# The gate product of the per-layer embedding, with two column halves multiplied side by side in row halves of TensorE's array

## The chip, the cores and the metric

The kernel runs on one core of one Trainium2 chip. The metric is the device time of one execution in microseconds; three executions of the kernel before took 1945.46, 1945.97 and 1947.1 us, so the median is 1945.97 us. The clock of TensorE has two levels, 1.2 and 2.4 GHz; the profile shows which was granted.

## What is computed

The reference is a two-layer decoder trunk on 1024 positions of 1024 channels, in float32. Layer 0 mixes positions by pooling, layer 1 by sliding-window attention; each layer then has a SwiGLU and, last, the update that this case is about:

```
gate = jax.nn.sigmoid(rms_norm(h, ple_norm_g[i]) @ w_ple_gate[i])
h = h + (p[i] @ w_ple_proj[i]) * gate
```

Here `h` is 1024 x 1024, `w_ple_gate[i]` is 1024 x 1024, `p[i]` is 1024 x 256 and `w_ple_proj[i]` is 256 x 1024. The first line's product is the gate product. It is done twice, once in each layer.

## The kernel before, in words

Every float32 product that has to be accurate is done as three products of rounded numbers. Each operand is split into a high part (rounded by a write as float32r) and a low part (what the rounding left), and `product` (L311 to L316) adds high x high, high x low and low x high in the same PSUM bank. A float32r matmul streams 512 columns of the weights past a stationary block of 128 x 128 of the activations.

The positions are cut into 8 tiles of 128, called by a pair number `i` and a parity `p`. In the embedding stage (`ple`) of a layer, one tile goes through these steps:

- `turn` (L390): TensorE transposes the normed tile `xn` in eight 128 x 128 blocks into PSUM banks 0 and 1.
- L397 on ScalarE and L401 on VectorE split the transposed tile into `xt_hi` and `xt_lo`.
- The gate product in `ple_pe` (L1401): for each column half `c` of 512 columns, eight blocks `k` of the contraction, three matmuls each, so 24 matmuls into bank `2 + 2p + c`, 48 for the tile. Between the two column halves stands `turn` of the next tile (L1427), so that the next tile's split runs beside the second half.
- The projection product (L1428 to L1435): 12 matmuls into banks 6 and 7.
- The sigmoid on ScalarE (L1442), one for each column half, out of the gate's bank into `ple_sig`.
- The multiplication (L1453) and the addition to the residual `H` (L1458) on VectorE.

The first tile of a layer is written differently: it goes block by block as its weights arrive (L1410 to L1418), with both column halves in turn. The last tile has no `turn` between its halves, since nothing follows it in the stage.

Each engine runs its own instructions in the order in which the program lists them, and waits on semaphores where it needs another engine. A semaphore named `gate` tells ScalarE that a column half is finished, `sig` that its sigmoid is done, `prod` that VectorE has multiplied. Two pairs of banks (2, 3 and 4, 5) are used in turn by the tiles, so a tile's gate product waits only for the sigmoid of the tile two before it.

Two other places of the kernel are read for comparison. The attention scores (L1667) are plain float32 matmuls with 64 rows of contraction: four instructions for one step, alternately on rows 0 to 63 and rows 64 to 127 of the array and into two banks; each shows as two records in the trace. The attention transposes (L1746) and the product with V (L1796, 64 output columns) stand around them. The pooling product (L314 on `w_pool`) is a float32r matmul of 256 columns.

Of the kernel before, what the change touches and what calls it, by code (L numbers as in the profile page):

```python
# [32 lines left out]
TILES = SEQ // P  # L33
PAIRS = TILES // 2
KD = D // P
HALF = 512
# [55 lines left out]
def trunk(nc, I, out):  # L92
    ctx = ExitStack()
    with ctx:
        credited = []

        def sem(name):
            return ctx.enter_context(nc.semaphore(name))

        def sem_c(name):  # L100
            s = sem(name)
            credited.append(s)
            return s
# [3 lines left out]
        class Phase:  # L107
# [17 lines left out]
            def free(self, e, i):  # L125
                return free(self.base[e] + i)
# [99 lines left out]
        xt_hi, xt_lo = [DD["xt0_hi"], DD["xt1_hi"]], [DD["xt0_lo"], DD["xt1_lo"]]  # L226
# [13 lines left out]
        ps = ctx.enter_context(nc.psum_tensor("ps", [P, 8, HALF], F32))  # L240

        def banks(b, n=2):
            return ps[:, b:b + n, :].rearrange("p b c -> p (b c)")
# [13 lines left out]
        BASE, n = {}, 0  # L257
# [54 lines left out]
        def product(pe, out_, lhs, rhs, first, last):  # L312

            pe.matmul(out_, lhs[0], rhs[0], start=first, stop=False)  # L314
            pe.matmul(out_, lhs[0], rhs[1], start=False, stop=False)  # L315
            return pe.matmul(out_, lhs[1], rhs[0], start=False, stop=last)  # L316
# [59 lines left out]
        def t_banks_read(pe, s, i, p):  # L376

            pe.wait_ge(s["lo"][1 - p], s.done("lo", i) if p else s.free("lo", i))
# [6 lines left out]
        def turn(pe, s, i, p):  # L385

            pe.wait_ge(s["xn"][p], s.done("xn", i))
            t_banks_read(pe, s, i, p)
            for k in range(KD):
                last = pe.transpose(banks(0)[:, k * P:(k + 1) * P], xn[p][:, k * P:(k + 1) * P], ident[:, :])  # L390
            last.then_inc(s["turned"][p], 1)
# [991 lines left out]
        def of_tile(work, L):  # L1383
# [4 lines left out]
        w_pg = (Z["w_ple_gate_hi"], Z["w_ple_gate_lo"])  # L1388
# [4 lines left out]
        G = {  # L1393
            "gate": [sem_c(f"ple_gate_ready{c}") for c in range(2)],
            "proj": sem_c("ple_proj_ready0"),
            "sig": [sem_c(f"ple_sigmoid_done{c}") for c in range(2)],
            "prod": [sem_c(f"ple_gated{c}") for c in range(2)],
        }


        def ple_pe(pe, L, i, p):  # L1401
            g, s, t = G, S[f"ple{L}"], TILES * L + 2 * i + p
            pe.wait_ge(s["lo"][p], s.done("lo", i))
            first_tile = isinstance(i, int) and i == 0 and p == 0

            def gate(c, k):
                return product(pe, ps[:, 2 + 2 * p + c, :], [x[p][:, k, :] for x in (xt_hi, xt_lo)],
                               [x[:, k, c * HALF:(c + 1) * HALF] for x in w_pg], k == 0, k == KD - 1)

            if first_tile:  # L1410
                for k in range(KD):
                    pe.wait_ge(w_ready, BASE[f"ple{L}"] + k + 1)
                    for c in range(2):
                        last = gate(c, k)
                        if k == KD - 1:
                            last.then_inc(g["gate"][c], 1)
                    if k == KD // 2 - 1:
                        turn(pe, s, 0, 1)  # L1418
            else:
                for c in range(2):  # L1420
                    if not isinstance(i, int) or i > 0:
                        pe.wait_ge(g["sig"][c], free(t - 1))
                    for k in range(KD):
                        last = gate(c, k)
                    last.then_inc(g["gate"][c], 1)
                    if c == 0 and 2 * i + p + 1 < TILES:
                        turn(pe, s, i + (p + 1) // 2, 1 - p)  # L1427
            pe.wait_ge(s["p_lo"][p], s.done("p_lo", i))  # L1428
            pe.wait_ge(w_ready, BASE[f"ple{L}"] + 10)
            for c in range(2):  # L1430
                pe.wait_ge(g["prod"][c], free(t))
                for k in range(2):
                    last = product(pe, ps[:, 6 + c, :], [x[:, k, :] for x in pT[p]],
                                   [x[:, k, c * HALF:(c + 1) * HALF] for x in w_pp], k == 0, k == 1)
                last.then_inc(g["proj"] if c == 0 else s["used"][p], 1)  # L1435
# [1035 lines left out]
        def _(pe):  # L2471
# [36 lines left out]

            ffn(0)
            ple_parts = [[(0, lambda i, p, L=L: ple_pe(pe, L, i, p))] for L in range(2)]  # L2510
            kv_parts = [(1, turned(s_kv)), (0, lambda i, p: kv_pe(pe, i, p)), (-1, lambda i, p: kv_turn(pe, i, p))]
            staggered(pe, ple_parts[0], after=kv_parts, head=False, unrolled=True)
# [54 lines left out]
```

## Time and profile before

| what | before |
|---|---|
| three runs, lowest, median, highest | 1945.46, 1945.97, 1947.1 us |
| span of the profiled execution | 1944.6 us |
| TensorE matmul busy | 1895.7 us, 97% |
| VectorE, ScalarE, GpSimd busy | 71%, 46%, 23% |
| granted TensorE clock, mean | 0.999 |
| embedding stage of layer 0, tiles 1 to 7 | 741.5 to 847 us |
| embedding stage of layer 1, tiles 1 to 7 | 1836 us to the end |

The span runs from the first to the last instruction of one profiled execution; of that execution the profile gives no other time, and the median of the runs lies 1.4 us above its span. A matmul's recorded duration contains the way through the array, which overlaps with the next matmul; what one matmul costs in a row of them is the distance from its start to the start of the next, called its pitch below. "PE" is the matmul side of TensorE, "PEld" the loading of stationary blocks.

### The profile page before, as it was taken

The page shows a single profiled execution, that of the slowest core. Times are in us where ns is not written, and L with a number is a line of the kernel's source. Part 1 is how long each engine was busy: PE and PEld are TensorE (multiplying, and loading weights), DVE is VectorE, ACT ScalarE, POOL GpSimd, SP SyncE. Part 2 cuts the span into 40 slices and gives each one's busy share as a digit, 9 for nine tenths or more (in the row PEclk, how much of TensorE's full clock was granted, in tenths as well). Part 3 has the DMA queues.
Part 4 walks back from the last instruction along what each step waited for, and adds up shares of the span by engine and source line. Part 5 has one row for each costly group of instructions (what it writes and reads, how often), then busy time and mean ns, then how long its engine had stood idle before and what let it go on. Part 6 is the DMA issues. An engine that isn't in the chain of part 4 may idle for free.

```text
span 1944.6 us, 28061 instructions
## 1 busy us (share of the span) xinstructions
PE 1895.7 (97%) x9006; PEld 1553.0 (80%) x9006; DVE 1380.3 (71%) x2143; ACT 895.7 (46%) x1734; POOL 451.3 (23%) x480
## 2 busy tenths in 40 slices
PE   7799999999999999999999998999999999999998
PEld 7778888888888877888865787888888888888787
DVE  4987777777777787465579458777777777777863
ACT  6744443444444454343268446444444434443631
POOL 2311222222122221110036211221212222222210
PEclk9999999999999999999999999999999999999999
DMA  5333323233332351454330113323333232335201
GB/s 203 109 98 98 96 82 92 80 101 98 97 92 81 93 189 54 136 189 147 92 130 12 49 66 98 102 76 103 97 97 92 81 97 81 97 102 189 88 34 64
DMA packets 228486, 193.74 MB, mean 100 GB/s; under 512 B 13248, under 2 KB 205120, under 8 KB 228416
## 3 DMA queue, kind: packets, MB, share of 16 engines
q1 hardware_dynamic: 224144, 188.63, 30.6%
q10 hardware_dynamic: 4272, 4.21, 0.7%
q8 instruction: 40, 0.66, 0.1%
q14 instruction: 30, 0.25, 0.0%
HBM read 163.43 MB, written 16.78 MB: 93 GB/s over the span
## 4 chain that ended last, share of the span: by engine, by line
PE 88%; DVE 6%; ACT 2%; issue 2%; DMA 1%; POOL 1%; SPq 0%; DVEq 0%; ACTq 0%; POOLq 0%
PE ps L828 14%; PE ps L830 14%; PE ps L829 14%; PE ps L314 7%; PE ps L316 7%; PE ps L315 7%; PE ps L925 7%; PE ps L926 7%; PE ps L927 7%; PE ps L1667 1%; PE ps L1796 1%; PE ps L390 1%; PE ps L633 1%; DVE t_lo L1262 1%; PE ps L1746 1%
## 5 line engine op out<-in xcount | busy, mean ns | idle before, releaser
L1250 DVE TENSOR_TENSOR H<-H,ps 128x512 f32<-128x512 f32 x496 | 327.9, 685 | 112.8 <-PE ps L927 111.1
L1112 POOL TENSOR_TENSOR s_raw<-s_raw,a_raw 128x512 f32<-128x512 f32 x66 | 88.1, 1336 | 765.9 <-DVE s_lo L1163 648.8
L828 PE MATMUL ps<-t_hi,s_hi 128*128 128x512 f32 x528 | 206.3, 391 | 8.6 <-DVE t_lo L1262 5.6
L830 PE MATMUL ps<-t_hi,s_lo 128*128 128x512 f32 x528 | 205.5, 389 | 0.0
L829 PE MATMUL ps<-t_lo,s_hi 128*128 128x512 f32 x528 | 205.5, 389 | 0.0
L1001 ACT ACTIVATE m<-ps 128x512 f32<-128x512 f32 x44 | 26.4, 600 | 264.0 <-PE ps L830 261.6
L829 PE MATMUL ps<-b_lo,a_hi 128*128 128x512 f32 x352 | 137.0, 389 | 0.0
L828 PE MATMUL ps<-b_hi,a_hi 128*128 128x512 f32 x352 | 137.0, 389 | 0.0
L830 PE MATMUL ps<-b_hi,a_lo 128*128 128x512 f32 x352 | 136.9, 389 | 0.0
L925 PE MATMUL ps<-wd_hi,d_ab_hi 128*128 128x512 f32 x336 | 130.7, 389 | 0.0
L926 PE MATMUL ps<-wd_lo,d_ab_hi 128*128 128x512 f32 x336 | 130.7, 389 | 0.0
L927 PE MATMUL ps<-wd_hi,d_ab_lo 128*128 128x512 f32 x336 | 130.7, 389 | 0.0
L828 PEld LDWEIGHTS ps<-t_hi,s_hi 128*128 128x128 f32 x528 | 99.1, 188 | 31.8 <-DVE t_lo L1262 7.2
L830 PEld LDWEIGHTS ps<-t_hi,s_lo 128*128 128x128 f32 x528 | 99.1, 188 | 20.7
L829 PEld LDWEIGHTS ps<-t_lo,s_hi 128*128 128x128 f32 x528 | 99.1, 188 | 20.3
L979 ACT ACTIVATE s_hi<-s_raw 128x512 fp32r<-128x512 f32 x132 | 82.7, 627 | 55.7 <-DVE s_raw L1112 55.7
L1163 POOL TENSOR_TENSOR a_lo<-a_raw,a_hi 128x512 fp32r<-128x512 f32 x60 | 80.9, 1348 | 114.2 <-ACT a_hi L979 114.2
L314 PE MATMUL ps<-w_ple_gate_hi,xt_hi 128*128 128x512 f32 x256 | 101.6, 397 | 1.8 <-DVE H L1250 0.9
L316 PE MATMUL ps<-w_ple_gate_hi,xt_lo 128*128 128x512 f32 x256 | 99.9, 390 | 0.0
L315 PE MATMUL ps<-w_ple_gate_lo,xt_hi 128*128 128x512 f32 x256 | 99.7, 389 | 0.0
L942 ACT ACTIVATE ps<-ps 128x512 f32<-128x512 f32 x88 | 51.2, 582 | 97.6 <-PE ps L927 90.8
L1156 DVE TENSOR_TENSOR wd_lo<-wd_raw,wd_hi 128x1024 fp32r<-128x1024 f32 x88 | 91.8, 1085 | 0.0
(296 smaller groups left out, 4891.7 us busy)
## 6 DMA issues: line engine op xcount, KB each, us to landing
a_raw<-in_w_ff_gate SPq DMA_DIRECT2D x88, 256.0 KB, 2.9
a_raw<-in_w_ff_up SPq DMA_DIRECT2D x88, 256.0 KB, 3.0
s_raw<-in_w_ff_up SPq DMA_DIRECT2D x88, 256.0 KB, 2.9
s_raw<-in_w_ff_gate SPq DMA_DIRECT2D x88, 256.0 KB, 3.1
wd_raw<-in_w_ff_down SPq DMA_DIRECT2D x44, 512.0 KB, 4.3
residual_spill<-H SPq DMA_DIRECT2D x24, 512.0 KB, 2.9
raw<-in_w_ple_gate SPq DMA_DIRECT2D x16, 512.0 KB, 5.4
back<-residual_spill SPq DMA_DIRECT2D x16, 512.0 KB, 5.0
```

Source lines behind the costliest of these rows:

```text
L314: pe.matmul(out_, lhs[0], rhs[0], start=first, stop=False)
L315: pe.matmul(out_, lhs[0], rhs[1], start=False, stop=False)
L316: return pe.matmul(out_, lhs[1], rhs[0], start=False, stop=last)
L828: pe.matmul(ps[:, bank, :], w[0], x[0], start=fresh and k == 0, stop=False, skip_group_check=not fresh)
L829: pe.matmul(ps[:, bank, :], w[0], x[1], start=False, stop=False, skip_group_check=not fresh)
L830: last = pe.matmul(ps[:, bank, :], w[1], x[0], start=False, stop=k == 3, skip_group_check=not fresh)
L925: pe.matmul(ps[:, bank, :], a[0], wd_hi[:, b, :], start=fresh, stop=False, skip_group_check=not fresh)
L926: pe.matmul(ps[:, bank, :], a[0], wd_lo[:, b, :], start=False, stop=False, skip_group_check=not fresh)
L927: pe.matmul(ps[:, bank, :], a[1], wd_hi[:, b, :], start=False, stop=True, skip_group_check=not fresh).then_inc(F["down"], 1)
L1112: eng.tensor_tensor(form_raw(name), W_RAW[name][:, :, :], form_raw(other) if other != "A21" else W_RAW["A21"][:, :, :], op).then_inc(summe ...
L1156: dve.tensor_tensor(wd_lo[:, slots, :], wd_raw[:, slots, :], wd_hi[:, slots, :].bitcast(F32), ALU.subtract).then_inc(F["wd"], 1)
L1250: dve.tensor_tensor(dst, dst, src, ALU.add).then_inc(F["summed"], 1)
```

## The change

The gate product of all tiles but the first of each layer is written in another way. A 128-row matmul becomes two 64-row matmuls, one on rows 0 to 63 of the array and one on rows 64 to 127. In the first half of the tile's work, column half 0 is multiplied by the upper 64 rows of every block and column half 1 by the lower 64 rows, the two taking turns instruction by instruction and going to two different banks. Then comes the next tile's `turn`, a wait of TensorE for its own two last matmuls of the first half, and the second half of the work with the rows exchanged, adding into the same two banks. The number of gate matmuls of such a tile rises from 48 to 96. Both column halves are now finished at the end of the tile.

```
@@ -1393,10 +1393,25 @@
             "proj": sem_c("ple_proj_ready0"),
+            "half": sem("ple_gate_half_rows_done"),
...
+        def gate_rows(pe, p, upper, begin):
...
+            last = [None, None]
+            for k in range(KD):
+                for n, (a, b) in enumerate(((0, 0), (0, 1), (1, 0))):
+                    for c in range(2):
+                        rows_ = slice(64 * upper[c], 64 * upper[c] + 64)
+                        x, w = (xt_hi, xt_lo)[a][p], w_pg[b]
+                        last[c] = pe.matmul(ps[:, 2 + 2 * p + c, :], x[rows_, k, :], w[rows_, k, c * HALF:(c + 1) * HALF],
+                                            start=begin and k == 0 and n == 0, stop=not begin and k == KD - 1 and n == 2)
+            return last
...
@@ -1420,11 +1435,13 @@
                 for c in range(2):
                     if not isinstance(i, int) or i > 0:
                         pe.wait_ge(g["sig"][c], free(t - 1))
-                    for k in range(KD):
-                        last = gate(c, k)
+                for last in gate_rows(pe, p, (0, 1), True):
+                    last.then_inc(g["half"], 1)
+                if 2 * i + p + 1 < TILES:
+                    turn(pe, s, i + (p + 1) // 2, 1 - p)
+                pe.wait_ge(g["half"], 2 * (t - L))
+                for c, last in enumerate(gate_rows(pe, p, (1, 0), False)):
                     last.then_inc(g["gate"][c], 1)
-                    if c == 0 and 2 * i + p + 1 < TILES:
-                        turn(pe, s, i + (p + 1) // 2, 1 - p)
```

TensorE's order in the middle of tile 1 of layer 0, before (`xt1` is this tile's transposed block, `xn0` the next tile's normed rows; the rows of L314 to L316 are the gate product):

```order
L316 MATMUL ps<-w_ple_gate_hi,xt1_lo 128x512
L390 MATMUL ps<-ident,xn0 128x128 [waits lo1,xn0]
L390 MATMUL ps<-ident,xn0 128x128 x7
L314 MATMUL ps<-w_ple_gate_hi,xt1_hi 128x512
L315 MATMUL ps<-w_ple_gate_lo,xt1_hi 128x512
```

The same place now (L1412 is the new gate product; x2 are its two row halves):

```order
L1412 MATMUL ps<-w_ple_gate_lo,xt1_hi 128x512 x2
L1412 MATMUL ps<-w_ple_gate_hi,xt1_lo 128x512 x2
L390 MATMUL ps<-ident,xn0 128x128 [waits lo1,xn0]
L390 MATMUL ps<-ident,xn0 128x128 x7
L1412 MATMUL ps<-w_ple_gate_hi,xt1_hi 128x512 [waits ple_gate_half_rows_done]
L1412 MATMUL ps<-w_ple_gate_hi,xt1_hi 128x512
```

The transposes stay where they were, in the middle of the tile; they are full-array instructions and now stand between row-half instructions, and the wait for the first half stands behind them.

TensorE's order in the middle of the last tile of layer 1, before (the second column half begins with a wait for a sigmoid):

```order
L315 MATMUL ps<-w_ple_gate_lo,xt1_hi 128x512
L316 MATMUL ps<-w_ple_gate_hi,xt1_lo 128x512
L314 MATMUL ps<-w_ple_gate_hi,xt1_hi 128x512 [waits ple_sigmoid_done1]
L315 MATMUL ps<-w_ple_gate_lo,xt1_hi 128x512
L316 MATMUL ps<-w_ple_gate_hi,xt1_lo 128x512
```

The same place now:

```order
L1412 MATMUL ps<-w_ple_gate_lo,xt1_hi 128x512 x2
L1412 MATMUL ps<-w_ple_gate_hi,xt1_lo 128x512 x2
L1412 MATMUL ps<-w_ple_gate_hi,xt1_hi 128x512 [waits ple_gate_half_rows_done]
L1412 MATMUL ps<-w_ple_gate_hi,xt1_hi 128x512
L1412 MATMUL ps<-w_ple_gate_lo,xt1_hi 128x512 x2
```

Here no transposes stand between the last matmul of the first half and the instruction that waits for it.

## Rows read from the trace of the kernel before

**Rows 1.** The page: its head, busy shares, granted clock, chain by engine.
```profile
span 1944.6 us, 28061 instructions
PE 1895.7 (97%) x9006; PEld 1553.0 (80%) x9006; DVE 1380.3 (71%) x2143; ACT 895.7 (46%) x1734; POOL 451.3 (23%) x480
PEclk9999999999999999999999999999999999999999
PE 88%; DVE 6%; ACT 2%; issue 2%; DMA 1%; POOL 1%; SPq 0%; DVEq 0%; ACTq 0%; POOLq 0%
```
**Rows 2.** The page's groups: line, engine, count, busy, mean ns, idle before.
```profile
L314 PE MATMUL ps<-w_ple_gate_hi,xt_hi 128*128 128x512 f32 x256 | 101.6, 397 | 1.8 <-DVE H L1250 0.9 <-DVE w_ple_gate_lo L290 0.8
```
**Rows 3.** Timeline of PE, a gate tile: start us, duration us, line, count.
```profile
759.05 0.39 PE L314 MATMUL ps<-w_ple_gate_hi,xt_hi 128*128 128x512 f32 x1
759.27 0.39 PE L315 MATMUL ps<-w_ple_gate_lo,xt_hi 128*128 128x512 f32 x1
...
764.26 0.40 PE L316 MATMUL ps<-w_ple_gate_hi,xt_lo 128*128 128x512 f32 x1
764.50 1.03 PE L390 MATMUL ps<-ident,xn 128*128 128x128 f32 x8
...
765.60 0.39 PE L315 MATMUL ps<-w_ple_gate_lo,xt_hi 128*128 128x512 f32 x1
```
**Rows 4.** Timeline of PEld: a gate load, loads of `turn`, loads of the scores.
```profile
759.28 0.19 PEld L316 LDWEIGHTS ps<-w_ple_gate_hi,xt_lo 128*128 128x128 f32 x1
...
764.50 0.79 PEld L390 LDWEIGHTS ps<-ident,xn 128*128 128x128 f32 x7
...
948.90 0.73 PEld L1667 LDWEIGHTS ps<-kT,qo 64*128 64x128 f32 x8 [0.35 <-issue]
```
**Rows 5.** Timeline of PE, pooling product of 256 columns, 12 pitches apart.
```profile
71.23 0.28 PE L316 MATMUL ps<-w_pool_hi,xt_lo 128*128 128x256 f32 x1
...
72.67 0.28 PE L316 MATMUL ps<-w_pool_hi,xt_lo 128*128 128x256 f32 x1
```
**Rows 6.** Timeline of PE in narrow windows: float32r, row-half scores, float32r.
```profile
948.59 0.39 PE L316 MATMUL ps<-x_turned_hi,w_q_lo 128*128 128x512 f32 x1
948.90 0.49 PE L1667 MATMUL ps<-kT,qo 64*128 64x256 f32 x2
949.23 0.38 PE L1667 MATMUL ps<-kT,qo 64*128 64x256 f32 x2
...
949.66 0.38 PE L1667 MATMUL ps<-kT,qo 64*128 64x256 f32 x2
949.97 0.50 PE L314 MATMUL ps<-x_turned_hi,w_q_hi 128*128 128x512 f32 x1
950.30 0.40 PE L315 MATMUL ps<-x_turned_lo,w_q_hi 128*128 128x512 f32 x1
```
**Rows 7.** Timeline of PE in narrow windows: attention transposes, then row-half scores.
```profile
1004.26 0.66 PE L1746 MATMUL ps<-ident,probs 128*128 128x128 f32 x4
1004.43 0.49 PE L1746 MATMUL ps<-ident,probs 128*128 128x128 f32 x3
1004.65 0.27 PE L1746 MATMUL ps<-ident,probs 128*128 128x128 f32 x1
1004.85 1.13 PE L1667 MATMUL ps<-kT,qo 64*128 64x256 f32 x8
1005.17 0.38 PE L1667 MATMUL ps<-kT,qo 64*128 64x256 f32 x2
```
**Rows 8.** Timeline of all engines, last tile of layer 1.
```profile
1931.05 0.39 PE L316 MATMUL ps<-w_ple_gate_hi,xt_lo 128*128 128x512 f32 x1
...
1931.47 0.60 ACT L1442 ACTIVATE ple_sig<-ps 128x512 f32<-128x512 f32 x1 [7.56 <-PE ps L316]
...
1936.91 0.60 ACT L1442 ACTIVATE ple_sig<-ps 128x512 f32<-128x512 f32 x1 [4.84 <-PE ps L316]
...
1938.37 0.69 DVE L1453 TENSOR_TENSOR tmp<-ps,ple_sig 128x512 f32<-128x512 f32 x1 [10.38 <-PE ps L316]
```

## The prediction

> **What bounds the kernel now.** I read the page first, then the groups of costly instructions, then the timeline of TensorE through one gate tile, and last the few places of the trace where the array already works in row halves. The page shows TensorE busy for 97% of the span, at a granted clock of 0.9 or more (2.4 GHz) in every slice, and 88% of the chain that ended last is matmuls [rows 1]. In the gate product TensorE hardly ever waits: 256 matmuls of L314 have 1.8 us of idle time before them in total [rows 2]. So in this stage a nanosecond on TensorE is a nanosecond on the span, in both directions, and the other engines follow.
>
> What one gate matmul costs is its pitch. From 759.05 to 764.26 us lie 23 pitches: 5.21 / 23 = 0.227 us [rows 3]. How much of this is streaming comes from the pooling product of half as many columns: 12 pitches from 71.23 to 72.67 are 0.120 us each [rows 5]. The difference, 0.227 - 0.120 = 0.107 us, is 256 columns, so 512 columns stream in about 0.2135 us and 0.0135 us is a fixed gap of every float32r matmul. This gap is all that two row halves side by side could hide; the streaming stays, because each half still sees all 512 columns.
>
> **The change, part by part.**
>
> *The pairs.* Tiles 1 to 7 of two layers have 14 x 48 = 672 full matmuls; they become 672 pairs. The scores show what a pair does: records of 64 rows start two at a time, and from 949.23 to 949.66 lie two such starts, 0.215 us each [rows 6]. That they run beside each other follows from the transposes, which need 0.109 us for one float32 record of 128 columns (1004.43 to 1004.65 is two pitches) [rows 7]: a record of 256 columns should need 0.218 us alone, and here two are done in 0.215. So a pair takes the time of one. But the scores are plain float32 records with a small gap (0.215 against two streams of 128 columns at 0.109), while the gap of 0.0135 us goes with float32r, whether the columns are 256 or 512. No row shows float32r in row halves. The bounds: below, the gap vanishes when two halves run beside each other, as nearest the scores' 0.215 us, at most to the streaming of 0.2135; above, the gap is taken in turn by both halves, 0.227 + 0.0135 = 0.2405. I take 0.227: each half has the same kind of matmul as before, with its own load, its own stream and its own gap, and the nearest row in kind is the float32r pitch. That is 0 us; the ends are 672 x -0.0115 = -7.7 (-9.1 at 0.2135) and 672 x 0.0135 = +9.1 us.
>
> On the same point the Trainium skill, "TensorE: Matmul & The Clock Gate", section "Part 3: Packing small matmuls", gives the span of a pack as one matmul plus about 4 ns for each further tile. By that an estimate for a pair would be 0.231 us and the 672 pairs would add 2.7 us; the trace's scores agree that a second tile is nearly free.
>
> *Loads.* A pair needs two loads of 128 columns where one stood. A gate load lasts 0.19 us and begins with the matmul before its own (759.28 against 759.27) [rows 3, 4], so before it is hidden. Two of them one behind the other would be 0.38 us and show. But seven transpose loads fit in 0.79 us and eight row-half loads in 0.73 us [rows 4], so loads overlap each other; I cost them at nothing. If that cover fails, a pair takes 0.38 us (a rival below).
>
> *Going into and out of row halves.* This is the term I am surest of, since the scores do it between float32r products. From the last full matmul at 948.59 to the second pair at 949.23 are 0.64 us, where 0.227 + 0.215 would do: 0.198 us lost on the way in. From the last pair at 949.66 to the second full matmul at 950.30 are 0.64 us against 0.215 + 0.227: 0.198 us on the way out [rows 6]. In each, about 0.09 us pass before the first instruction of the new kind starts, and about 0.11 us more before its successor does. With transposes: the first of them has 1004.43 - 1004.26 = 0.17 us to its successor instead of 0.109, 0.06 more, so the way out into `turn` costs 0.09 + 0.06 = 0.15 us; from the last transpose (1004.65) to the second pair (1005.17) are 0.52 us against 0.109 + 0.215, so 0.196 us back [rows 7]. Before, `turn` costs nothing extra: 764.50 to 765.60 is 1.10 us, which is eight times 0.109 and one 0.227 [rows 3].
>
> The first half of the work lies between the projection of the tile before and `turn`, the second between `turn` and this tile's projection. So a tile with `turn` has four changes: 0.198 + 0.15 + 0.196 + 0.198 = 0.742 us. There are 12 such tiles, 8.9 us. The last tile of each layer has one way in and one way out, 0.396 us, together 0.8 us. That is 52 changes and 9.7 us.
>
> The Trainium skill, "TensorEngine Tiling (Array Packing)", section "Key Properties", says that changing the tiling mode drains TensorE; the trace agrees, with about 0.09 us before the new kind starts and 0.11 us after.
>
> *The wait for the first half.* In 12 tiles the eight transposes (0.87 us) stand between the last matmul of the first half and the waiting instruction, while that matmul needs 0.39 us to be recorded as ended and the signal about 0.03 us more (1931.05 + 0.39 to 1931.47, ScalarE's start after such an end) [rows 8]. The wait is over before it is reached: 0 us, and behind it queue only TensorE's own matmuls. In the last tile of each layer nothing covers it: 0.39 + 0.03 + 0.11 (the first load of a new batch, as above) - 0.23 = 0.30 us, twice, 0.6 us.
>
> *The sigmoids.* Column half 0 used to be ready in mid-tile; now both come at the end, so ScalarE does two of 0.60 us in a row while TensorE does the projection (12 x 0.227 = 2.7 us). In the last tile the one sigmoid of this place starts at 1936.91 and VectorE's first multiplication at 1938.37 waits for the projection, not for it [rows 8]. Two sigmoids from 1936.91 end at 1938.11, and the second multiplication waits for six more projection matmuls, 6 x 0.227 = 1.4 us after the first. ScalarE idles before them, 4.84 us in the last tile [rows 8], so nothing that is queued behind gets late. 0 us; if the projection's cover were gone, 0.6 us a tile at most, 8 us in all.
>
> *Sum.* Pairs 0, changes 9.7, waits 0.6: +10.3 us. On the profiled span, 1944.6 + 10.3 = 1954.9 us; the median of the runs lies 1.4 us above that span, so the time is 1945.97 + 10.3 = 1956.3 us.
>
> **Rivals.**
>
> *The gap is hidden (not slower).* While one half is in its gap the other streams, and the pair falls to the 0.215 us of the scores or to 0.2135. It decides if the pair is below 0.217 us: then -6.5 to -9.1 us stand against +10.3. For it: the scores' pitch. Against it: it belongs to another type, and each half must still wait out its own gap. Time: 1945.97 + 10.3 - 7.7 = 1948.6 us, 1947.2 at the lowest, which is no change that can be measured. Even here the kernel isn't faster, because all that can be hidden (9.1 us) is less than the changes of shape cost.
>
> *The changes are cheaper than in the attention (faster).* If the loads were pulled ahead across the change, only the 0.09 us would remain, 52 x 0.09 = 4.7 us; with the gap fully hidden and the waits, 4.7 + 0.6 - 9.1 = -3.8 us, 1942.2 us. Against it: three of the four changes read above show the later 0.11 us as well, and the fourth 0.06 [rows 6, 7].
>
> *The gap is shared.* Both halves take it in turn, 0.2405 us a pair: +9.1 more, 1945.97 + 19.4 = 1965.4 us. For it: twice the instructions and loads go through one engine, and two float32r streams write twice as many results at once as the scores do, which no row shows. Against it: the scores' second record costs nothing visible.
>
> *The halves don't run beside each other (the change doesn't do what it says).* If loads wait for one another a pair is 0.38 us, 672 x 0.15 = +103 us, some 2059 us; if the streams do, 0.454 us, +153 us, some 2109 us. Against it speak the scores and the loads above; for it only that float32r in row halves is nowhere in the trace.
>
> **How the numbers follow.** Chances: the forecast (a pair within some 4 ns of 0.227, so 1953.5 to 1959) 0.50; gap hidden 0.21; cheaper changes 0.06; gap shared or something between it and the forecast 0.13; not beside each other 0.10. What can be told from no change here is about 0.2%, 3.9 us. Slower then holds the forecast, the shared gap and the halves that don't overlap, 0.73; same is the hidden gap, 0.21; faster 0.06. The range reaches from the lower end of the hidden gap, 1947, to the shared gap, 1966, and leaves out the last two ends, 0.16.
>
> **What would show it.** In the profile after, L1412 in a gate tile should start pairs every 0.227 us; 0.215 or 0.240 there decides between the rivals at once. The first pair after a projection and the first projection after a pair should each show about 0.2 us more than their pitch, and `turn` the same on both sides; a tile 1 to 6 should take about 0.74 us more than before. In the last tile a stop of some 0.3 us should stand before the second half. TensorE should have no wait for ScalarE or VectorE in the stage that it did not have. The prediction is wrong if the pairs have another pitch, if the changes cost clearly less than 0.15 us, or if time moves outside the two embedding stages.

## The result, and the profile after

The changed kernel takes 1957.45 us (median of four runs, 1956.95 to 1957.84); the kernel before took 1945.72 us (median of four runs). The ratio is 1.006 with a 95% interval of 1.0048 to 1.0072: slower by 0.6%, or 11.7 us. The forecast was 1956.3 us, +10.3. The profiled executions have spans of 1944.6 and 1955.2 us, 10.6 apart.

By PE's timeline, the stage of layer 0, from the first projection matmul of tile 0 to the transposes behind tile 7, took 104.59 us before (741.63 to 846.22) and takes 110.21 now (741.78 to 851.99). From the same matmul in layer 1 (1836.02 and 1840.67) to the end of the span it is 108.6 and 114.5 us. So the two stages gained 11.5 us, and the rest of the profiled execution is 1.0 us shorter. The runs of the kernel before lie up to 1.9 us apart, so this 1.0 us is no effect that can be told. That the profiled span came so close to the forecast 1954.9 is luck; the median and the stages agree on 11.5 to 11.7.

The page of the changed kernel, the lines that answer to [rows 1] and [rows 2] (the first three: span, busy time and share, granted clock in 40 slices; then the group of one of the three gate lines: count, busy us, mean ns, idle before):

```profile
span 1955.2 us, 29405 instructions
PE 1908.2 (98%) x9678; PEld 1551.6 (79%) x9678; DVE 1380.3 (71%) x2143; ACT 895.6 (46%) x1734; POOL 451.9 (23%) x480
PEclk9999999999999999999999999999999999999999
L1412 PE MATMUL ps<-w_ple_gate_hi,xt_hi 64*128 64x512 f32 x448 | 90.7, 402 | 0.2
```

There are 672 matmuls more, which is the number of pairs; VectorE and ScalarE are busy for the same time as before, the granted clock is 0.9 or more in every slice as before, and the gate matmuls sit idle for 0.2 us in all. So the time went into TensorE's own sequence. The timeline of PE through tile 2 of layer 0 (start us, duration us, line, count) answers to [rows 3] and shows where it went:

```profile
759.75 0.39 PE L316 MATMUL ps<-w_ple_proj_hi,pT_lo 128*128 128x512 f32 x1
760.07 0.50 PE L1412 MATMUL ps<-w_ple_gate_hi,xt_hi 64*128 64x512 f32 x2
760.40 0.40 PE L1412 MATMUL ps<-w_ple_gate_lo,xt_hi 64*128 64x512 f32 x2
...
762.49 0.39 PE L1412 MATMUL ps<-w_ple_gate_lo,xt_hi 64*128 64x512 f32 x2
...
764.53 0.39 PE L1412 MATMUL ps<-w_ple_gate_lo,xt_hi 64*128 64x512 f32 x2
...
765.43 0.39 PE L1412 MATMUL ps<-w_ple_gate_hi,xt_lo 64*128 64x512 f32 x2
765.75 1.09 PE L390 MATMUL ps<-ident,xn 128*128 128x128 f32 x8
766.78 0.50 PE L1412 MATMUL ps<-w_ple_gate_hi,xt_hi 64*128 64x512 f32 x2
767.11 0.40 PE L1412 MATMUL ps<-w_ple_gate_lo,xt_hi 64*128 64x512 f32 x2
...
772.14 0.39 PE L1412 MATMUL ps<-w_ple_gate_hi,xt_lo 64*128 64x512 f32 x2
772.46 0.50 PE L314 MATMUL ps<-w_ple_proj_hi,pT_hi 128*128 128x512 f32 x1
772.80 0.40 PE L315 MATMUL ps<-w_ple_proj_lo,pT_hi 128*128 128x512 f32 x1
...
775.41 0.50 PE L1412 MATMUL ps<-w_ple_gate_hi,xt_hi 64*128 64x512 f32 x2
```

Two matmuls start at each row of L1412: the halves run beside each other. From 764.53 to 765.43 lie four steps, 0.225 us each by these rounded starts: a pair costs what a full matmul cost. Around it the four changes of the array's shape: 759.75 to 760.40 is 0.65 us where two pitches would be 0.45; 765.43 to 767.11, with the transposes between, is 1.68 where 1.33 would do; 772.14 to 772.80 is 0.66 instead of 0.45. Together 0.20 + 0.35 + 0.21 = 0.76 us. The tile takes 775.41 - 760.07 = 15.34 us. The same tile took 14.53 us before, from 759.05 [rows 3] to the next tile's first gate matmul (PE's timeline before):

```profile
773.57 0.39 PE L314 MATMUL ps<-w_ple_gate_hi,xt_hi 128*128 128x512 f32 x1
```

### The profile page after: what moved, and what is told of

It is laid out like the page before. It is cut to its first block, busy times and chain, and to the rows that moved or that the text cites. A ratio compares the mean times of both kernels' runs of the same rounds, so it can differ in the third digit from the quotient of the medians.

```text
span 1955.2 us, 29405 instructions
## 1 busy us (share of the span) xinstructions
PE 1908.2 (98%) x9678; PEld 1551.6 (79%) x9678; DVE 1380.3 (71%) x2143; ACT 895.6 (46%) x1734; POOL 451.9 (23%) x480
## 4 chain that ended last, share of the span: by engine, by line
PE 88%; DVE 6%; ACT 2%; issue 2%; POOL 1%; DMA 1%; SPq 0%; POOLq 0%; DVEq 0%; ACTq 0%
PE ps L828 14%; PE ps L829 14%; PE ps L830 14%; PE ps L1412 8%; PE ps L926 7%; PE ps L927 7%; PE ps L925 7%; PE ps L314 5%; PE ps L315 5%; PE ps L316 5%; PE ps L1684 1%; PE ps L1813 1%; PE ps L390 1%; PE ps L633 1%; DVE t_lo L1262 1%
## 5 line engine op out<-in xcount | busy, mean ns | idle before, releaser
L1412 PE MATMUL ps<-w_ple_gate_hi,xt_hi 64*128 64x512 f32 x448 | 90.7, 402 | 0.2
L1412 PE MATMUL ps<-w_ple_gate_hi,xt_lo 64*128 64x512 f32 x448 | 87.7, 388 | 0.0
L1412 PE MATMUL ps<-w_ple_gate_lo,xt_hi 64*128 64x512 f32 x448 | 87.3, 387 | 0.0
```

Of the source, the lines that this page charges most:

```text
L1412: last[c] = pe.matmul(ps[:, 2 + 2 * p + c, :], x[rows_, k, :], w[rows_, k, c * HALF:(c + 1) * HALF], start=begin and k == 0 and n == 0, st ...
```

## The experiments

The theory: a pair costs one full matmul, no more and no less, and the time lost is paid per change of the array's shape. Its rivals: the loss is paid per pair, or comes from the order (column half 0 finished late, a change of bank with every block). All runs are compared with the kernel before, run beside them on the same chip (1946.04 us for the first four, 1946.15 for the last two).

**Full rows, in the changed kernel's order.** The row halves are taken out, the order is kept.

```
-                    for k in range(KD):
-                        last = gate(c, k)
-                    last.then_inc(g["gate"][c], 1)
-                    if c == 0 and 2 * i + p + 1 < TILES:
-                        turn(pe, s, i + (p + 1) // 2, 1 - p)
+                for k in range(KD):
+                    lasts = [gate(c, k) for c in range(2)]
+                    if k == KD // 2 - 1 and 2 * i + p + 1 < TILES:
+                        turn(pe, s, i + (p + 1) // 2, 1 - p)
+                for c in range(2):
+                    lasts[c].then_inc(g["gate"][c], 1)
```

> Full 128-row matmuls as in the kernel before, but the two column halves take turns block by block and both end with the tile, as in the changed kernel: no row halves, no change of the array's shape, no wait for the first half. Theory (the cost is the changes of shape, the late end of column half 0 is hidden by the projection): 1945 to 1947 us, pitch 0.227 us. Rival (the later sigmoid of column half 0, or the change of bank with every block, costs something): up to 8 us more, 1954.

Measured: 1945.85 us, ratio 0.9999 (0.9989 to 1.0008). The order costs nothing: the late end of column half 0 is hidden, as the prediction had it, and so is the change of bank with every block of three matmuls. That rival falls. (The changed kernel changes bank with every instruction; that this costs nothing by itself is seen in its pairs, which keep the pitch of 0.227 us.)

**Row halves for one block of eight.** `ROW_BLOCKS` is 1; the other blocks are full matmuls.

```
-            for k in range(KD):
+            for k in range(ROW_BLOCKS):
...
+                for k in range(ROW_BLOCKS, KD):
+                    product(pe, ps[:, 2 + 2 * p, :], [x[p][:, k, :] for x in (xt_hi, xt_lo)],
+                            [x[:, k, 0:HALF] for x in w_pg], False, False)
```

> Row halves only for the first of the eight contraction blocks in each half of the work (84 pairs instead of 672); the other seven blocks are full matmuls, column half 0 before the transposes and column half 1 behind them. The array changes shape 4 times in each of 14 tiles, 56 times instead of 52. Theory (the price is per change, some 0.2 us): as slow as the changed kernel or a little slower, 1957 to 1958.5 us. Rival (the price is per pair, an eighth of them remain): +1.5 us, about 1947.

Measured: 1959.26 us, ratio 1.0071 (1.0055 to 1.0088). With an eighth of the pairs the kernel is as slow as with all of them, even a little slower: 13.2 us over the kernel before instead of 11.7. That is 0.8 us over the upper end of what was expected. In the profiled executions the two stages themselves, read as above, are only 0.2 us longer than in the changed kernel (11.7 us over before against 11.5): the last tiles pay for two more changes of shape each, but no longer wait for the first half, as full matmuls stand in between. The rest of the 1.5 us lies outside the stages, and no run here says why. PE's timeline in tile 2, at the start of the tile:

```profile
759.66 0.39 PE L316 MATMUL ps<-w_ple_proj_hi,pT_lo 128*128 128x512 f32 x1
759.98 0.50 PE L1414 MATMUL ps<-w_ple_gate_hi,xt_hi 64*128 64x512 f32 x2
760.31 0.40 PE L1414 MATMUL ps<-w_ple_gate_lo,xt_hi 64*128 64x512 f32 x2
760.55 0.39 PE L1414 MATMUL ps<-w_ple_gate_hi,xt_lo 64*128 64x512 f32 x2
760.87 0.50 PE L314 MATMUL ps<-w_ple_gate_hi,xt_hi 128*128 128x512 f32 x1
761.21 0.40 PE L315 MATMUL ps<-w_ple_gate_lo,xt_hi 128*128 128x512 f32 x1
...
775.32 0.50 PE L1414 MATMUL ps<-w_ple_gate_hi,xt_hi 64*128 64x512 f32 x2
```

Three pairs go in and out at the same 0.32 + 0.33 us as 24 did, and the tile takes 775.32 - 759.98 = 15.34 us again. The loss isn't paid per pair.

**One row half after the other.** The loop over the two column halves is put outside.

```
-            for k in range(KD):
-                for n, (a, b) in enumerate(((0, 0), (0, 1), (1, 0))):
-                    for c in range(2):
+            for c in range(2):
+                for k in range(KD):
+                    for n, (a, b) in enumerate(((0, 0), (0, 1), (1, 0))):
```

> The changed kernel with the 24 matmuls of one row half first and then the 24 of the other, instead of taking turns; the same instructions, changes of shape and waits. Theory (the halves run beside each other only because they alternate): the 672 pairs take two pitches each, +672 x 0.227 = +152 us, about 2110 us. Rival (the array takes later matmuls of the other half ahead, or a half-row matmul is cheaper by itself): clearly less, 1957 to 2050.

Measured, in a single run: 2088.88 us. Without taking turns the halves cost nearly two pitches, so the change does what it says only because neighbours in the program stand on different rows. The 21 us less than expected are seen where the first half ends (PE's timeline; the program lists all of the first half's 24 matmuls before any of the second's):

```profile
774.54 0.39 PE L1412 MATMUL ps<-w_ple_gate_hi,xt_hi 64*128 64x512 f32 x1
...
775.00 0.39 PE L1412 MATMUL ps<-w_ple_gate_hi,xt_lo 64*128 64x512 f32 x1
775.00 0.61 PE L1412 MATMUL ps<-w_ple_gate_hi,xt_hi 64*128 64x512 f32 x2
775.34 0.50 PE L1412 MATMUL ps<-w_ple_gate_lo,xt_hi 64*128 64x512 f32 x2
775.57 0.49 PE L1412 MATMUL ps<-w_ple_gate_hi,xt_lo 64*128 64x512 f32 x2
775.80 0.39 PE L1412 MATMUL ps<-w_ple_gate_hi,xt_hi 64*128 64x512 f32 x1
```

Three steps in a row have two matmuls: the last three of the first half and the first three of the second. About three pitches, 0.7 us, are saved at each of the 28 places, some 19 to 20 us.

**The projection in row halves too.** Its first pass follows the gate's first pass, its second the gate's second; the array then changes shape only around the transposes.

```
+                for last in proj_rows(pe, p, (0, 1), True):
+                    last.then_inc(g["half"], 1)
                 if 2 * i + p + 1 < TILES:
                     turn(pe, s, i + (p + 1) // 2, 1 - p)
...
+                for c, last in enumerate(proj_rows(pe, p, (1, 0), False)):
+                    last.then_inc(g["proj"] if c == 0 else s["used"][p], 1)
```

> The projection of tiles 1 to 7 is written in row halves too, its first pass ahead of the transposes with the gate's first pass and its second pass behind the gate's second: 168 more pairs, but the array changes shape only around the transposes and at the ends of a stage, some 29 times instead of 52. Theory (price per change): 12 tiles x 0.40 + ends and last tiles 1.5 = +6.3 us, 1951 to 1953 us. Rival (price per pair): 840 / 672 of the change's 11.7 us, +14.6, about 1960.

Measured: 1964.33 us, ratio 1.0094 (1.0077 to 1.0111). The expectation missed: slower than the changed kernel, and by itself this looks like the price per pair. The waits of PE say otherwise (PE's timeline in tile 1, where the bracket shows the idle time before an instruction and what ended it; VectorE's timeline there; and PE's list of waits: us in total, times, longest):

```profile
751.18 0.39 PE L1412 MATMUL ps<-w_ple_gate_hi,xt_lo 64*128 64x512 f32 x2
754.93 0.49 PE L1423 MATMUL ps<-w_ple_proj_hi,pT_hi 64*128 64x512 f32 x2 [3.36 <-DVE tmp L1490]
```

```profile
752.36 1.23 DVE L1381 TENSOR_TENSOR H<-H,back 128x1024 f32<-128x1024 f32 x1
753.51 1.28 DVE L1490 TENSOR_TENSOR tmp<-ps,ple_sig 128x512 f32<-128x512 f32 x2
```

```profile
PE ps L1423 <- DVE tmp L1490: 6.7, 2, 3.4
```

In the first tiles VectorE still works off the feed-forward's results, and multiplies tile 0 only at 753.51. The projection's first pass now stands half a tile earlier and needs the banks that this multiplication reads, so TensorE stops for 3.4 us in each layer. The stop costs more than itself, for behind it the granted clock falls to the lower level, 1.2 GHz (from:to, length, PE's busy time and instructions, granted clock as a share of 2.4 GHz, where 0.71 is a mean over both levels, DMA share and GB/s; then PE's timeline):

```profile
751.60:754.90 3.30, 0.00 (x0) 1.00 0.00 0
755.00:757.00 2.00, 2.00 (x12) 0.71 0.03 8
757.00:759.00 2.00, 2.00 (x12) 0.50 0.00 0
```

```profile
757.05 1.97 PE L390 MATMUL ps<-ident,xn 128*128 128x128 f32 x8
758.94 0.63 PE L1412 MATMUL ps<-w_ple_gate_hi,xt_hi 64*128 64x512 f32 x2
```

From the projection's first pair to the gate's first behind the transposes are 754.93 to 758.94, 4.01 us, and 4.16 in layer 1 (1857.62 to 1861.78); the next run, which doesn't stop, takes 780.13 to 782.60, 2.47 us. So the low clock costs some 3.2 us beside the 6.7 us of stops. Both are a fault of the experiment, so it was made again without them. (Of the 18.3 us over the kernel before, 0.7 us more are the last tiles' waits for the first half and about 1.3 lie outside the two stages; some 6.4 are left for 29 changes, 0.22 us each.)

**The same from tile 2 on.** Tile 1 keeps the full projection (`if m > 1` ahead of both passes).

> The run before with the projection in row halves, but from tile 2 on; tile 1 keeps the full projection, so that its first pass doesn't wait for VectorE's late multiplication of tile 0 (3.4 us in each layer in the run before). Theory (price per change of shape; a middle tile had 14.86 us in that run, 0.33 more than the 14.53 before): two layers x (tile 1 0.8 + five tiles 0.33 + last tile 0.9) = +6.8 us, 1952 to 1954 us, clearly under the changed kernel's 1957.4. Rival (price per pair, 816 instead of 672): 1960 us.

Measured: 1953.85 us, ratio 1.0039 (1.0025 to 1.0053), 7.7 us over the kernel before instead of 11.7, with 144 pairs more than the changed kernel: as expected from the price per change, and the rival falls. PE's timeline in a middle tile, where gate and projection follow each other:

```profile
774.69 0.39 PE L1412 MATMUL ps<-w_ple_gate_hi,xt_hi 64*128 64x512 f32 x2
...
779.90 0.39 PE L1412 MATMUL ps<-w_ple_gate_hi,xt_lo 64*128 64x512 f32 x2
780.13 0.39 PE L1423 MATMUL ps<-w_ple_proj_hi,pT_hi 64*128 64x512 f32 x2
...
781.58 1.09 PE L390 MATMUL ps<-ident,xn 128*128 128x128 f32 x8
782.60 0.50 PE L1412 MATMUL ps<-w_ple_gate_hi,xt_hi 64*128 64x512 f32 x2
...
789.54 0.39 PE L1412 MATMUL ps<-w_ple_gate_hi,xt_hi 64*128 64x512 f32 x2
```

From the gate's last pair to the projection's first is one pitch (779.90 to 780.13), because both are row halves; only the transposes still cost. The tile takes 789.54 - 774.69 = 14.85 us, 0.49 less than in the changed kernel and 0.32 more than before.

**The transposes in two parts.** Four of the eight stand in the middle of the first half's pairs, four at its end.

```
+                if quarter and k == KD // 2 - 1:
+                    quarter()
...
+                for last in gate_rows(pe, p, (0, 1), True, (lambda: part(range(0, 4))) if nxt else None):
                     last.then_inc(g["half"], 1)
+                if nxt:
+                    part(range(4, 8))
```

> The changed kernel with the next tile's eight transposes cut into four in the middle of the first half's pairs and four at its end: the same instructions, two more changes of shape in each of 12 tiles. Theory (price per change): 24 changes, 12 x 0.40 = +4.8 us over the changed kernel, 1962 to 1963 us. Rival (the price hangs on the pairs, or on the transposes as such): no change, 1957.5 us.

Measured: 1965.57 us, ratio 1.0102 (1.0085 to 1.0119), 19.4 us over the kernel before, which is 7.7 more than the changed kernel where 4.8 was expected; the expected range was missed by 2.6 us. The rival (no change) falls. Most of what is over the 4.8 is a wait that the earlier transposes run into in tile 1 of each layer (PE's waits: us in total, times, longest), and the price itself is in a tile without that wait (PE's timeline):

```profile
PE ps L1407 <- DVE xn L373: 2.9, 2, 1.5
```

```profile
761.64 0.50 PE L1421 MATMUL ps<-w_ple_gate_hi,xt_hi 64*128 64x512 f32 x2
...
764.61 0.66 PE L1407 MATMUL ps<-ident,xn 128*128 128x128 f32 x4
765.19 0.50 PE L1421 MATMUL ps<-w_ple_gate_hi,xt_hi 64*128 64x512 f32 x2
...
777.35 0.50 PE L1421 MATMUL ps<-w_ple_gate_hi,xt_hi 64*128 64x512 f32 x2
```

The tile takes 777.35 - 761.64 = 15.71 us, 0.37 more than in the changed kernel for two changes more, 0.19 us each; 12 x 0.37 + 2.9 = 7.3 of the 7.7 us.

Put side by side, with the changes of shape counted in each trace. Taken off are the wait just named and, where nothing stands between the halves of a last tile, its wait for the first half (0.36 us each, shown below):

| kernel | over before, us | waits, us | changes | pairs | us per change |
|---|---|---|---|---|---|
| projection in halves from tile 2 | 7.7 | 0.7 | 33 | 816 | 0.21 |
| the changed kernel | 11.7 | 0.7 | 52 | 672 | 0.21 |
| one block of eight in halves | 13.2 | 0 | 56 | 84 | 0.24 |
| transposes in two parts | 19.4 | 3.6 | 76 | 672 | 0.21 |

The price per change stays between 0.21 and 0.24 us while the pairs go from 84 to 816. Over the two stages of the profiled executions alone the four are 7.4, 11.5, 11.7 and 19.1 us over before, and with the same waits taken off that is 0.20 to 0.21 us a change in all four. By what these runs show, row halves can't make this product faster: a pair has the pitch of a full matmul, so with no change of shape at all it would only draw level.

Part of how the price comes about stands in PEld's timeline, first before, then now, around the first transpose of tile 2 (the bracket is again the idle time before):

```profile
764.26 0.14 PEld L390 LDWEIGHTS ps<-ident,xn 128*128 128x128 f32 x1
```

```profile
764.76 0.19 PEld L1412 LDWEIGHTS ps<-w_ple_gate_hi,xt_hi 64*128 64x128 f32 x2
765.75 0.86 PEld L390 LDWEIGHTS ps<-ident,xn 128*128 128x128 f32 x8 [0.35 <-issue]
```

Before, the first transpose's block is loaded at 764.26, beside the last gate matmul of this half (764.26 [rows 3]). Now it is loaded at 765.75, at the start of the transpose itself and 0.32 us after the last pair started. So the load that used to be hidden isn't pulled ahead across the change of shape.

## Why the prediction was right, and where it was too small

- *TensorE bounds the stage*: held. The busy time of the other engines moved by 0.6 us at most, and what the two stages lost on TensorE appeared in the time.
- *The pairs, 0.227 us*: held. Pairs settle at the pitch of full matmuls (764.53 to 765.43), so the gap of float32r is neither hidden nor taken twice, and the two rivals that rested on it fall. The estimate from the Trainium skill, "TensorE: Matmul & The Clock Gate", section "Part 3: Packing small matmuls", 0.231 us, came out 4 ns too high; the measurement decides.
- *Loads*: held. The two loads of a pair take 0.19 us together, as one took before (764.76 in PEld's timeline above), so they run beside each other, and the pitch stays as it was.
- *The changes of shape, 0.742 us a tile and 9.7 us in all*: right in kind and place, a little small. The four changes by the same reading are 0.76 us a tile. A whole tile lost 0.81 us in layer 0 and 0.85 in layer 1 (1853.37 to 1867.86 before, 1858.96 to 1874.30 now), 0.07 and 0.11 more than forecast; over 12 tiles that is 1.1 us, most of the distance between 10.3 and 11.7. The term left out is the stretch after each change: the nine steps from 760.40 to 762.49 are 0.232 us each instead of 0.227, about 0.05 us a half. It doesn't belong to row halves alone, and the trace of before had it: behind `turn`, nine steps from 765.60 [rows 3] to 767.68 are 0.231 us each, and behind the scores, four from 950.30 [rows 6] to 951.23 are 0.232 (PE's timeline before):

```profile
767.68 0.39 PE L315 MATMUL ps<-w_ple_gate_lo,xt_hi 128*128 128x512 f32 x1
951.23 0.39 PE L316 MATMUL ps<-x_turned_hi,w_q_lo 128*128 128x512 f32 x1
```

  The prediction's windows end where this stretch begins, at 765.60 and 950.30, so "`turn` costs nothing extra" was a little too good, and the stretch was put at nothing. With it the sum closes: 0.76 for the four changes, 0.10 for the two halves and 0.02 for the first steps of the projection are 0.88 us over even pitches (60 of 0.2265 and eight of 0.109, 14.46 us), and the tile before was already 0.07 us over them in layer 0 and 0.03 in layer 1. That a change drains TensorE, as the Trainium skill, "TensorEngine Tiling (Array Packing)", section "Key Properties", has it, agrees with the 0.32 us from the last matmul of one kind to the first of the next (759.75 to 760.07, 765.43 to 765.75, 772.14 to 772.46), 0.09 over a pitch.
- *The wait for the first half*: held in 12 tiles, where no wait appears. In the two last tiles it was forecast at 0.30 us and is 0.36: PE's timeline there

```profile
1941.03 0.39 PE L1412 MATMUL ps<-w_ple_gate_hi,xt_lo 64*128 64x512 f32 x2
1941.50 0.50 PE L1412 MATMUL ps<-w_ple_gate_hi,xt_hi 64*128 64x512 f32 x2
1941.84 0.39 PE L1412 MATMUL ps<-w_ple_gate_lo,xt_hi 64*128 64x512 f32 x2
```

  is 0.81 us for two pitches of 0.227, together 0.45.
- *The sigmoids, nothing*: held; the run with full rows in the same order shows it by itself.
- *The rival that the changes are cheaper than in the attention*: falls: it needed the loads to be pulled ahead across the change, and PEld's timeline shows that they aren't; a change costs the same as there or a little more. *That the halves don't run beside each other*: falls; the run with one half after the other shows what that would have cost.

What stays open is why a pair keeps the gap of 0.0135 us: that two streams don't fill each other's gap is shown, its cause isn't. Nor do the runs split a change's price into emptying the array and loading it anew beyond what the start times show. The later 0.11 us, for one, isn't peculiar to a change of shape: it stands behind the stop in the last tile too (1941.50 to 1941.84 is 0.34 us), where the shape stays the same.

## What to carry to other kernels

Splitting a matmul with a full contraction into two row halves side by side gains nothing where the pair has the pitch of the full matmul: read the pitch, take off the streaming, and only the remainder (here 0.0135 us of 0.227) is there to be won. Each change between full-array and row-half instructions cost some 0.2 us here (0.19 to 0.24 by the way it is counted), so count the changes per tile before the matmuls, and if row halves are needed, bring the neighbouring products and transposes into the same shape. A kernel that already mixes the two, as the attention did, gives the price before anything is written.

## What the runs showed that I had not expected

- Matmuls on one row half start ahead of earlier ones of the program that stand on the other half: three of them ran beside the last three of the half before (775.00 to 775.57, in the run with one half after the other), which saved about 0.7 us at each such place.
- After a change of shape the pitch stays a little high, 0.232 us on average over nine pairs, before it comes down to 0.227; the same stands behind the transposes of the kernel before, where the shape doesn't change.
- A stop of 3.4 us in TensorE was followed by a stretch at the lower clock level (granted clock 0.71, then 0.50), which cost about half as much again as the stop.
- An order that moves a product half a tile earlier met a late VectorE only in the first tiles of each stage (3.4 us, twice), while all later tiles were free of it; one middle tile would not have shown it.
